# Later loads of the first norms' learned rows and of a block of x, and loads of u into buffers of their own

## The edit

The two learned rows wait for the end of step 44 of the down projection. The last block of x is loaded behind two more blocks of weights. The 8 blocks of u get buffers of their own (0 to 31 KB, where the keys and the mLSTM's rows lay) and semaphores that were used earlier, and wait for the spill of u and for `den_done`; they no longer take buffers of the ring. Right behind them three blocks of w_in (the sixth to eighth of the values') are loaded into ring buffers 5 to 7, which wait for `den_dve`, and then the rest in the stream's order, the first five of them into buffers 0 to 4. The order in which blocks are split and multiplied is as it was.

```diff
--- before.py
+++ after.py
@@ -107,7 +107,12 @@
 POOL_LO_MERGE = ()
 POOL_LO = POOL_LO_NORM + POOL_LO_SIG + POOL_LO_MERGE
 RAW, RAW_MORE, RAW_LAST = 5, 8, 2
-B_MORE, B_LAST = B_UT, B_WM + 4
+B_MORE, B_LAST = B_WV, B_WM + 4
+
+ONCE = B_WV - B_UT
+
+LOADS = list(range(1, B_WV)) + list(range(B_WV + RAW, B_WV + RAW + 3))
+LOADS += [b for b in range(B_WV, B_END) if b not in LOADS]
 
 
 
@@ -230,7 +235,8 @@
         w_hi = at("w_hi", 152, [P, SPLIT, 1024], F32R)
         w_lo = at("w_lo", 168, [P, SPLIT, 1024], F32R)
         w_raw = [at(f"w_raw{n}", kb, [P, 1024]) for n, kb in enumerate((184, 192, 196, 200, 188))] + \
-                [at(f"w_raw{RAW + n}", kb, [P, 1024]) for n, kb in enumerate((108, 112, 116, 120, 124, 132, 140, 144, 60, 64))]
+                [at(f"w_raw{RAW + n}", kb, [P, 1024]) for n, kb in enumerate((140, 144, 132, 124, 116, 120, 112, 108, 60, 64,
+                                                                                                  0, 4, 16, 20, 8, 12, 24, 28))]
 
         ident = at("ident", 204, [P, P])
         ident_r = at("ident_r", 204.5, [P, P], F32R)
@@ -383,8 +389,10 @@
 
         def raw_slot(b):
 
+            if b < B_UT:
+                return b % RAW
             if b < B_MORE:
-                return b % RAW
+                return RAW + RAW_MORE + RAW_LAST + b - B_UT
             if b < B_LAST:
                 return (b - B_MORE) % (RAW + RAW_MORE)
             n = (b - B_LAST) % (RAW + RAW_MORE + RAW_LAST)
@@ -427,7 +435,7 @@
             src = stream[b]
             nk, n = src.shape[1], src.shape[2]
             sp.dma_start(w_raw[raw_slot(b)][:, 0:nk * n].rearrange("p (k n) -> p k n", k=nk), src
-                         ).then_inc(raw_loaded[raw_slot(b)], 16)
+                         ).then_inc(raw_in(b)[0], 16)
 
         def split_done(b):
 
@@ -437,6 +445,9 @@
 
         def raw_in(b):
             slot = raw_slot(b)
+            if B_UT <= b < B_WV:
+                signal, counted = once_in[b - B_UT]
+                return signal, counted + 16
             before = 0
             if slot >= RAW + RAW_MORE:
                 before = 1
@@ -514,6 +525,9 @@
          qpad_done, qconv_step, qfeat_ready) = sems(
             "q_left kv_left zq_left rot_made q_roped k_roped q_turned k_turned qst_zero qst_ready attk_ready "
             "qpad_done qconv_step qfeat_ready")
+
+        once_in = ((quarter_in[0], 16 * (UNITS + 1)),) + tuple((x, 16 * (UNITS + 2)) for x in quarter_in[1:]) + (
+            (silu_done, 2 * UNITS), (prod_done, 2 * UNITS), (f1_lo, ITEMS_ALL), (f1_hi, ITEMS_ALL))
         bias_zero, gate_zeroed, row_act, row_dve, key_left, pad_done, conv_step, keys_ready = sems(
             "bias_zero gate_zeroed row_act row_dve key_left pad_done conv_step keys_ready")
         arg_done, exp_done, s_done, a_made, den_done, den_dve, r_hi, r_done, p_made, p_sum, phi_ready, plo_ready = sems(
@@ -1259,6 +1273,8 @@
         STREAM_BEFORE = 66
 
         VECS_BEHIND = 50
+
+        ROWS_BEHIND = 44
         MIX_ACT = {58: (("first", 0),), 59: (("first", 1),), 61: (("second", 0),), 62: (("second", 1),), 63: (("first", 2),),
                    64: (("first", 3),), 67: (("second", 2),), 68: (("second", 3),), 71: (("keep", 0),), 72: (("keep", 1),),
                    74: (("split", 0),), 75: (("keep", 2),), 76: (("keep", 3), ("split", 1))}
@@ -2587,6 +2603,7 @@
             pool.dma_start(rope[:, :, :, :].rearrange("p b s n -> p (b s n)"), table("rope")).then_inc(small_in, 16)
             for g in range(GROUPS):
                 hidden_pool(pool, g)
+            pool.wait_ge(*step_done(ROWS_BEHIND))
             pool.dma_start(gain_a[:, :], row("ffn1_norm_post")).then_inc(gains_in, 16)
             pool.dma_start(gain_b[:, :], row("mix_norm_pre")).then_inc(gains_in, 16)
             mix_norm_pool(pool)
@@ -2646,11 +2663,13 @@
             for b in range(5, NB):
                 load_x(b)
             ffn1_sp(sp)
-            for b in range(1, B_END):
-                if b == RAW:
+            for b in LOADS:
+                if b == RAW + 2:
                     stage(sp, NB - 1)
-                if b == B_UT:
-                    load(sp, b, [(spilled, 16 * NB)])
+                if B_UT <= b < B_WV:
+                    load(sp, b, [(spilled, 16 * NB), (den_done, 1)])
+                elif B_WV + RAW <= b < B_WV + RAW + 3:
+                    load(sp, b, [(den_dve, 5)])
                 elif b >= B_LAST and not raw_users(b):
 
                     load(sp, b, [consumed(B_UT + KD - 1)])
```

## The program it belongs to

```python
h = h + 0.5 * rms_norm(swiglu(rms_norm(h, ffn1_norm_pre), ffn1_w1, ffn1_w2), ffn1_norm_post)   # width 2816
u = rms_norm(h, mix_norm_pre)
z = u @ w_in            # attention q/k/v, mLSTM q/k/v, output gate, input and forget gates, two branch gates
ya = windowed_gqa(...) @ w_branch_attn
hm = mlstm_bidirectional(q, k, v, gates)        # rms_norm per head, times mlstm_norm, times sigmoid(z_mo)
ym = hm @ w_branch_mlstm
h = h + rms_norm((sigmoid(bg[..., :D]) * ya + sigmoid(bg[..., D:]) * ym) @ w_out, mix_norm_post)
h = h + 0.5 * rms_norm(swiglu(rms_norm(h, ffn2_norm_pre), ffn2_w1, ffn2_w2), ffn2_norm_post)
h = h + rms_norm((p @ w_ple_proj) * sigmoid(rms_norm(h, ple_norm_pre) @ w_ple_gate), ple_norm_post)
```

## Where the time went without the edit

| | |
|---|---|
| time, median of 3 runs | 1059.22 us (1059.11 to 1061.18) |
| the profiled execution | 1057.79 us; span of its slowest core (core 4) 1056.0 us |
| spans of the 8 cores | 1047.7 to 1056.0 us |
| TensorE busy | 1023.8 us (97%) |
| VectorE, ScalarE, GpSimd busy | 796.8 us (75%), 546.9 us (52%), 192.8 us (18%) |
| memory traffic | 185.10 MB, mean 175 GB/s |
| chain that ended last | PE 81%, DVE 7%, DMA 6%, ACT 4%, issue 2% |
| gain_a, gain_b | 512 KB each, 12.4 and 15.3 us from issue to landing |

### One profiled run, no edit

The page is one execution under the profiler, slowest core; times in us unless marked ns, Lnnn a source line. Parts: engine busy times, 40 slices in busy tenths (PEclk is TensorE's granted clock), DMA queues, the critical chain, the costliest instruction groups (busy, mean ns, idle before and its releaser), DMA issues.

```text
span 1056.0 us, 13589 instructions; the slowest of 8 cores (1047.7 to 1056.0 us)
## 1 busy us (share of the span) xinstructions
PE 1023.8 (97%) x4813; PEld 845.8 (80%) x4813; DVE 796.8 (75%) x1067; ACT 546.9 (52%) x849; POOL 192.8 (18%) x164
## 2 busy tenths in 40 slices
PE   7999999999999999999999999999979999999997
PEld 5888888888888888887888888898767889778775
DVE  6876766766766776676778788887987937999797
ACT  7543343333333333344434475655465746688686
POOL 2603211220220220220000000036244423000000
PEclk9999999999999999999999999999999999999999
DMA  7133423424323332589886665794245399999993
GB/s 220 23 90 110 130 80 95 135 70 118 119 90 103 111 114 76 167 224 285 261 265 207 192 218 151 206 253 156 68 129 166 124 218 311 323 320 320 323 322 118
DMA packets 128036, 185.10 MB, mean 175 GB/s; under 512 B 8827, under 2 KB 65201, under 8 KB 127970
## 3 DMA queue, kind: packets, MB, share of 16 engines
q1 hardware_dynamic: 119522, 153.98, 48.9%
q0 software_dynamic: 8448, 30.27, 8.9%
HBM read 159.31 MB, written 24.90 MB: 174 GB/s over the span
## 4 chain that ended last, share of the span: by engine, by line
PE 81%; DVE 7%; DMA 6%; ACT 4%; issue 2%; SPq 0%; DVEq 0%; ACTq 0%
PE acc L472 25%; PE acc L474 25%; PE acc L473 25%; DMA w_raw<-ffn_w 4%; DVE w_lo L458 3%; DMA down_raw<-ffn_w 2%; ACT w_hi L454 1%; PE acc L791 1%; PE acc L1787 1%; DVE keys L1620 1%; PE acc L1781 1%; PE acc L2323 1%; DMA w_raw<-w_in 1%; ACT junk L1291 1%; PE acc L1885 0%
## 5 line engine op out<-in xcount | busy, mean ns | idle before, releaser
L458 DVE TENSOR_TENSOR w_lo<-w_raw,w_hi 128x1024 fp32r<-128x1024 f32 x135 | 173.5, 1309 | 45.8 <-ACT w_hi L454 44.2
L454 ACT ACTIVATE w_hi<-w_raw 128x1024 fp32r<-128x1024 f32 x150 | 156.4, 1057 | 81.5 <-PE acc L474 45.7
L472 PE MATMUL acc<-S_hi,item_hi 128*128 128x512 f32 x336 | 130.7, 389 | 0.0
L473 PE MATMUL acc<-S_lo,item_hi 128*128 128x512 f32 x336 | 130.7, 389 | 0.0
L474 PE MATMUL acc<-S_hi,item_lo 128*128 128x512 f32 x336 | 130.7, 389 | 0.0
L472 PE MATMUL acc<-item_hi 128*128 128x512 f32 x308 | 121.1, 393 | 2.6 <-DVE item_lo L911 2.6
L474 PE MATMUL acc<-item_hi,item_lo 128*128 128x512 f32 x308 | 120.6, 392 | 0.0
L473 PE MATMUL acc<-item_lo,item_hi 128*128 128x512 f32 x308 | 120.4, 391 | 0.0
L911 DVE TENSOR_TENSOR item_lo<-item_f,item_hi 128x512 fp32r<-128x512 f32 x85 | 74.5, 877 | 58.7 <-ACT item_hi L896 58.7
L472 PE MATMUL acc<-A_hi,item_hi 128*128 128x512 f32 x284 | 112.1, 395 | 0.7 <-DVE A_lo L709 0.7
L474 PE MATMUL acc<-A_hi,item_lo 128*128 128x512 f32 x284 | 111.3, 392 | 0.0
(11 more groups left out here) (366 smaller groups left out, 2104.8 us busy)
## 6 DMA issues: line engine op xcount, KB each, us to landing
w_raw<-ffn_w SPq DMA_DIRECT2D x66, 512.0 KB, 14.3
w_raw<-w_in SPq DMA_DIRECT2D x46, 512.0 KB, 6.2
quarter<-ffn_w SPq DMA_DIRECT2D x88, 256.0 KB, 4.0
down_raw<-ffn_w SPq DMA_DIRECT2D x88, 256.0 KB, 5.5
down_raw<-hid_dram SPq DMA_DIRECT2D x77, 256.0 KB, 4.6
hid_dram<-hid_sum POOLq DMA_DIRECT2D x11, 1024.0 KB, 5.8
hid_dram<-hid_f POOLq DMA_DIRECT2D x11, 512.0 KB, 3.2
x_in<-x SPq DMA_DIRECT2D x8, 512.0 KB, 10.2
```

Source lines behind the costliest of these rows:

```text
L454: nc.scalar.activation(w_hi[:, b % SPLIT, :], w_raw[raw_slot(b)][:, :], ACT.Copy).then_inc(whi_ready, 1)
L458: nc.vector.tensor_tensor(w_lo[:, b % SPLIT, :], w_raw[raw_slot(b)][:, :], w_hi[:, b % SPLIT, :].bitcast(F32), ALU.subtract).then_inc(wlo_ ...
L472: nc.tensor.matmul(acc, a_hi, b_hi, start=first, stop=False, skip_group_check=more)
L473: nc.tensor.matmul(acc, a_hi, b_lo, start=False, stop=False, skip_group_check=more)
```

## Forecast, written ahead of the run

TensorE, busy for 97% of the span, was taken to set the time, with idle time mostly where transfers are late; 3 us (rows), 0.3 (x) and 3 (u) sum to 6.3, so 1059.2 goes to 1053 us, range 1048.5 to 1057.5.

## Timing with the edit

New time over old: 0.9919, so faster.

The kernel after took 1050.72 us (median of 4 runs, 1050.47 to 1051.17) against 1059.16 us of the kernel before in the same comparison: a ratio of 0.9919, 95% interval 0.9907 to 0.9931, so 8.4 us less. Its profiled execution has a span of 1048.9 us on the slowest core. Five experiments ran on another chip that granted a lower clock throughout and are told of apart.

What follows compares the result with a forecast made beforehand.

Steps and rivals of the forecast that it cites:

- the term for u: From 845 to 1040 us: u and weights issued earlier win 3 us of the 7.2 us TensorE loses.
- The lead: Before 845 us: eight to eleven more 0.5 MB blocks go out, an estimated 13 to 17 us of transfer.
- The term for the rows: Start of the down projection, 466 to 488 us: rows moved to step 44 win 3 us, idle time and clock together.
- The term for x: Stretch at 672 us: x behind two weight blocks wins 0.3 us of the 1.36 us TensorE loses.
- The strongest way to the other side: Full buffers lose the lead, rows delay down blocks, early burst delays gates or x: 1061.5 us; slower by over 0.2% 0.04.

Runs made afterwards that it cites:

- Five experiments: On a lower-clock chip: the kernel after unchanged (1159.11, 1158.64 us), with the rows early again (1159.61, 1160.16 us), and with all weights behind u late (1159.79 us).
- the weights late: The kernel after, but all weights behind u wait for the attention's output, u still early; 1159.79 us against 1158.64 for the kernel after.

## Review

### Why the prediction was right in its direction and range, and where its terms were wrong

The main cause of the 8.4 us is that transfers run earlier: u and the first weights behind it are issued before the attention's output is made, in a stretch (801 to 845 us) in which the DMA engines were busy for only 46% of the time. FFN 2, from the split of the mixer's output to that of its last hidden block, took 104.9 to 110.9 us before and takes 104.9 us on every core now, 6.0 us less on the slowest. With this part alone the kernel took 1056.0 us against 1064.0 of the kernel before on the same chip (ratio 0.9922), and with everything else in place and u issued late again it took 1061.42 us there (0.9975). The second cause is the later load of the two learned rows: the down projection took up to 207.7 us and takes 203.0 to 203.8 us now, 3.9 us less from the slowest core before to the slowest core after. Against these 9.9 us stand 2.9 us by which the slowest core after (core 0) is behind the slowest before (core 4) in other stages, 1.1 us ahead of the down projection and 1.8 between it and the attention's output.

- The forecast was 1053 us as a sum of 3 us for the rows, 0.3 us for x and 3 us for u; 1050.7 us was measured. The direction and the range held; the sum was 2.1 us short, and the term for u was the one most in error.
- The term for u was mis-sized. It was set to 3 us because TensorE's idle time from 845 to 1040 us was 7.2 us in all and "much of" it was put down to hand-over between the vector engines. The lead was read rightly: the 246 GB/s in place of 144 in the 44 us from 801 on are an estimated 4.5 MB more, or 8 to 9 blocks of 0.52 MB, where eight to eleven were forecast (eleven would be 18 us of transfer at 315 GB/s, and not the 17 of the prediction). That much of the 7.2 us is no missing block is borne out too: in the same stretch of core 4, 3.8 us of idle time remain after the change (1.75 and 2.09), so it fell by 3.3 us, about the term. But the idle time understates the loss: FFN 2 got 6.0 us shorter. So the step that failed is that the loss was taken to be the idle time.
- A window that holds the same instructions shows it. FFN 2 on core 4, from the last start of mg_lo to that of ht_lo (the low parts of the mixer's merged output and of FFN 2's hidden blocks), before and then after:

```profile
918.90:1029.80 110.90, 105.52 (x499) 85.06 (x498) 98.03 (x99) 85.02 (x96) 0.00 (x0) 1.00 1.00 321
```

```profile
916.00:1020.90 104.90, 103.22 (x499) 85.62 (x498) 97.49 (x100) 86.17 (x98) 0.00 (x0) 1.00 0.99 315
```

  The same 499 matmuls are in both, at a granted clock of 1.00. The idle time went from 5.4 to 1.7 us, 3.7 of the 6.0 us; the other 2.3 lie in the time that the profile calls busy. The busy time of the weight loads (PEld) is nearly the same for the same work, 85.1 and 85.6 us. The Trainium skill, page "Perfetto Trace Analysis", section "Identifying the Most-Contended Engine", says that the busy share of matmuls is a bad measure of how close a kernel is to its limit since they are pipelined, and points, beside the rate of arithmetic, to the busy share of weight loads. This trace agrees: the share of weight loads rose from 76.7% to 81.6%, about as much as the stage got shorter, and that of matmuls only from 95.1% to 98.4%.
- The start of the down projection shows the other loss. Core 4 before and then after, in a window of 60 us:

```profile
440.00:500.00 60.00, 57.37 (x246) 46.98 (x245) 37.50 (x52) 26.66 (x44) 9.02 (x9) 0.97 0.92 253
```

```profile
440.00:500.00 60.00, 60.00 (x266) 49.71 (x265) 40.94 (x58) 27.91 (x47) 7.92 (x7) 1.00 0.90 252
```

  Here 20 matmuls were missing; at 60/266 = 0.226 us each that is 4.5 us, where the idle time was 2.63 us and a granted clock of 0.97 over 60 us is an estimated 1.8 more. The down projection was 4.6 us longer than its undisturbed 203.1 us. The count serves here because undisturbed cores have 265 to 267 matmuls in that window. Between 925 and 1035 us it would not: the eight cores of the kernel after have 519 to 533 there, all with an FFN 2 of 104.9 us.
- The term for the rows was right as a mechanism, and 3 us was somewhat low for the stage, which got 3.9 us shorter from slowest core to slowest core. With the two rows' load alone put off to step 44, the down projection took 203.0 to 203.1 us on all cores, and the lowered clock behind the idle time (0.97 from 440 to 500 us on core 4) was gone. The time of that kernel fell by only 2.2 us (0.9979, 0.9968 to 0.9989). The last third didn't take the rest back: FFN 2 took the slowest core 114.1 us, and 114.0 us the slowest core of the kernel with x later alone on the same chip. Between the down projection and the attention's output it took 3.2 us longer than that core (175.2 against 172.0); ScalarE waited for w_in blocks for 11.7 us there against 0.4, but the cause stays open.
- What the rows add on top of the early u wasn't measured on one chip: the kernels meant for it ran on a chip with a granted clock of 0.86 on its slower die, where the kernel before took 1160 us and no kernel differed from it by more than 1.7 us. The profiles suggest about 5 us, an estimate across chips. With u early alone the four cores that lost nothing at the down projection ended as those of the kernel after do (1046.7 to 1047.1 us against 1045.4 to 1048.9), and the four that lost there, which set the time, ended at 1052.1 to 1054.3 us. So the like ratios of u alone (0.9922) and of the whole change (0.9919) don't mean that the rows are worth nothing: the kernel before took 1064.0 us in one comparison and 1059.2 in the other, and the kernels 1056.0 and 1050.7.
- The term for x, 0.3 us, was about right: TensorE's idle time between 660 and 720 us fell from 0.36 to 1.77 us down to 0.15 to 0.20 us with this part alone, and the time by 0.1% with an interval that holds zero.
- The strongest way to the other side did not come. The rows at step 44 disturbed nothing (203.0 to 203.8 us for the down projection), and full buffers did not take the lead back: on core 4 ScalarE waited 14.4 us for ffn_w blocks between 925 and 1035 us and waits for none now, while SyncE waits 83.7 us for free buffers instead of 54.9. Why it was so tight before can be counted: behind the attention's output (843.5 us on core 4) there were still to come the last 3 blocks of u, 96 blocks from the first w_in block for the values to the last of FFN 2, and the five learned rows of the later norms (0.52 MB each), 54.5 MB in all. At the 305 GB/s of 845 to 1024 us that is an estimated 179 us, so until about 1024; the last wait for an FFN 2 block in the chain ended at 1024.0 us (1012.76 + 11.20), with the DMA engines busy for 99% of that time. Begun some 20 us earlier, it no longer makes ScalarE wait.

### What to carry to other kernels

Where a last stage is bound by transfers, look for the stretch ahead of it in which the DMA engines are half idle, and ask which wait keeps the next blocks from being issued there: here it was a tensor in the way (the attention's output, at 843 us), and buffers elsewhere that could be loaded from 817 us on removed it. More buffers alone did nothing that showed; the earlier issue did. Size such a loss by how long the same instructions take on the fastest core against the slowest, and not by the idle time of TensorE alone (3.7 of 6.0 us here). The time is that of the slowest core: where two places lose time, a ratio for one part alone doesn't say what the other is worth. Compare ratios from different chips only beside their absolute times and the spans of their cores.

### What the runs showed of the hardware that was not expected

- One core of a pair loses and the other doesn't. In the kernel before the down projection was disturbed on cores 0, 2, 4 and 6 (205.6 to 207.7 us) and on none of the odd ones (203.1 to 203.4), and with u early alone on 0, 2, 5 and 7: one of each pair 0/1, 2/3, 4/5, 6/7 both times (with x later alone on 1, 5 and 7, and not on 2 or 3). The Trainium skill, page "HBM Reference", section "Specifications (TRN2)", says that the two cores of a memory domain share its bandwidth, about 358 GB/s for each; the 301 to 325 GB/s that each core moved between 925 and 1035 us in the kernel before lie below that figure, and which cores form a pair in memory no run here shows by itself.
- The same kernel is bound by other things on a chip with a lower granted clock. At a mean clock of 0.86 on its slower die the kernel before took 1160.0 us and the change was worth 0.9 to 1.7 us; at 0.99 and more it was worth 8.4. On that chip FFN 2 took cores 4 to 7 117.4 to 117.5 us in the kernel after and 117.2 to 117.5 with the weights late, with 0.29 us of idle TensorE in 117 us on core 4 of both.
- On core 4 before, the 2.63 us of idle time at the start of the down projection were followed by a granted clock of 0.96 between 488 and 520 us, and the stage lost 4.6 us in all. On core 6, idle for 2.48 us, the clock stayed at 1.00 between 440 and 500 us, and the stage lost 3.2 us (206.3 against 203.1).
